# Rounding and splitting each weight chunk in two halves, the front half in the middle of a projection

## The chip, the cores and the metric

The kernel runs on one core of a Trainium2 chip (trn2). The metric is the device time of one execution in microseconds; less is better. The time before is 3312.91 us, the median of three runs (3312.38 to 3314.21).

## What is computed

One inference step of a two-layer decoder trunk: layer 0 mixes tokens with an mLSTM matrix memory, layer 1 with a Mamba-2 scan, and each is followed by a convolutional feed-forward block. There are 256 prompt tokens and 8 samples of 4 tokens, so T = 288 columns everywhere. Cut to what matters:

```python
for i in range(DEPTH):                      # 2 layers
    hn = _rmsnorm(x, norm_mix[i])
    if i % 2 == 0: out = _mlstm_mixer(hn, ...)   # 8 heads: hn @ a_w_in, chunk scan, @ a_w_out
    else:          out = _mamba_mixer(hn, ...)   # 8 groups: hn @ b_w_in, conv, scan, gated norm, @ b_w_out
    x = x + out
    hn = _rmsnorm(x, norm_ffn[i])
    u = causal_dwconv(hn @ f_w_up[i])            # 2048 -> 11264
    g, val = jnp.split(u, 2, axis=-1)
    x = x + (silu(g) * val) @ f_w_down[i]        # 5632 -> 2048
y = _rmsnorm(x, norm_final)
```

All of it is in float32, and all matrix work runs over weights that are read once from memory.

## The kernel before

**The projections.** Every weight matrix is cut into chunks of 128 output columns by 16 tiles of the contracted axis: a buffer of 128 x 2048 floats (1 MB). The chunks of the down projections have 11 tiles (128 x 1408). There are 482 chunks after each other, numbered by `Count`. A float32 product is made of three faster ones: the weight is rounded to `w_hi` (ScalarE, in the type fp32r), the rest `w_lo = w_raw - w_hi` is made on VectorE, and the input has the same two parts `hn_hi`, `hn_lo`. `gemm` (L398) issues three matmuls for each tile: w_hi by hi (L407), w_hi by lo (L408), w_lo by hi (L409), 48 for a full chunk, 33 for a down chunk.

**The buffers of weights.** `w_raw`, `w_hi` and `w_lo` have two buffers each, and chunk c uses number c mod 2. SyncE loads chunk c when `w_low` tells that chunk c-2 is split (`load`, L338). ScalarE's `split` (L698 to L702) waits for the load and for `chunk_done`: TensorE has finished chunk c-2. VectorE's `split` (L1043 to L1047) waits for ScalarE's. TensorE's `gemm` waits for `w_low` of its chunk. Both splits of chunk c+2 are issued in the step that belongs to chunk c, just behind the instruction that takes the result of chunk c out of PSUM.

**The order of the work** is written out by hand, for each engine apart, as a list of steps; each engine does its list strictly in order and waits on semaphores.

- mLSTM (`a_head`): a head u has 6 chunks, j = 0 to 5. TensorE does `gemm(j)`, then step j of the scan of the head before (`a_mix`). VectorE and ScalarE do `a_mix(j)` first, and then `a_take` (VectorE: the result out of PSUM) and `split` of the chunk two further on. In `a_mix(3)` VectorE makes the normaliser and the head's output `a_h` (L1200 to L1205), and TensorE's `a_mix(3)`, behind `gemm(3)`, waits for it by `a_htmp`. TensorE's `a_mix(1)` waits for ScalarE's copies of keys and values (L804 to L811, `a_kv0_tok`), its `a_mix(4)` for VectorE's first update of the state (L1217, `a_cadd`). The scan of the last head runs beside the first 8 chunks of the output projection in the same way.
- Feed-forward (`ffn`): 44 up chunks and 32 down chunks for each of two halves; `pair` does the convolution and the gate of two chunks, `down` the residual.
- Mamba (`b_group`): a group has 10 chunks, j = 0 to 9; the first six are convolved, the last four are the gate. VectorE's step j is: `b_take` (L1393, L1396), for odd j the six decay instructions of `b_mix(j+1)` (L1450 to L1452), `split`, for odd j `b_weights` (L1461 `b_dec`, L1463 `b_x`), for even j `b_outputs` (L1471 to L1478), and `b_post` (the taps L1405 to L1409, the gate L1411). POOL copies the convolution's edges (L1681), multiplies `b_xw` (L1715) and fades the state `b_s` (L1726). `b_group_norm` (L1482 to L1493) ends the scan of a group; twice in the loop and twice after it an output projection (`out_part`) follows that needs its result `b_out_lo`.

## Time and profile before

| | |
|---|---|
| median of 3 runs | 3312.91 us |
| the profiled execution | 3311.35 us, of which the span 3309.7 us |
| TensorE matmul busy | 3126.7 us (94%), 23228 matmuls |
| VectorE busy | 2109.6 us (64%) |
| ScalarE busy | 1337.5 us (40%) |
| POOL busy | 908.0 us (27%) |
| mean granted TensorE clock | 0.972 |
| DMA | 545.86 MB, mean 165 GB/s |

The program runs through its stages in this order (us of the span, roughly): start 0 to 54, mLSTM to 535, first feed-forward to 1378, the Mamba gate chunk and groups to 2448, second feed-forward to the end. A share of busy time is an average over these; PE, the matrix engine, is full in some and not in others.

### The profile page before, as it was taken

Reading aid. Unit: us, or ns where it says so; the run is one execution under the profiler, and the core shown is the slowest. Engines: PE = TensorE matmul, PEld = TensorE weight load, DVE = VectorE, ACT = ScalarE, POOL = GpSimd, SP = SyncE. Lnnn points to the kernel's source line nnn. Section 1 sums busy time; section 2 is a strip of 40 time slices with the busy share of each in tenths; the row PEclk is TensorE's granted clock in tenths of the full one; section 3 lists DMA queues with packets and bytes.
Section 4 is the critical chain, followed back from the end, with each engine's and each line's share of the span. In section 5 each row is a group of like instructions: output and inputs, shape, how many; then the busy total and the mean of one; then the engine's idle time right before and its main releaser. Section 6 shows DMA issues by size and latency. Waiting matters only on the chain.

```text
span 3309.7 us, 63483 instructions
## 1 busy us (share of the span) xinstructions
PE 3126.7 (94%) x23228; PEld 3056.7 (92%) x23228; DVE 2109.6 (64%) x3130; ACT 1337.5 (40%) x1741; POOL 908.0 (27%) x1139
## 2 busy tenths in 40 slices
PE   7999999999999999998888888988899999999997
PEld 7999999999999999988788887987799999999997
DVE  5655567676457775567775676676677774476744
ACT  5333335444334444443443343343354443344432
POOL 2110113322012331224541443343432320023221
PEclk9999999999999999999898999999899999999999
DMA  5455454444454444535444444444544445544444
GB/s 202 156 185 180 154 178 166 165 165 150 162 173 165 164 153 165 181 131 195 159 155 164 159 168 160 162 175 160 181 158 164 161 154 165 176 165 165 157 158 143
DMA packets 91404, 545.86 MB, mean 165 GB/s; under 512 B 11688, under 2 KB 12528, under 8 KB 43904
## 3 DMA queue, kind: packets, MB, share of 16 engines
q1 hardware_dynamic: 71872, 466.98, 41.7%
q0 software_dynamic: 19392, 76.98, 6.3%
q8 instruction: 92, 1.51, 0.2%
q14 instruction: 48, 0.39, 0.0%
HBM read 510.92 MB, written 32.99 MB: 164 GB/s over the span
## 4 chain that ended last, share of the span: by engine, by line
PE 74%; DVE 7%; issue 6%; ACT 4%; POOL 4%; DMA 3%; DVEq 0%; POOLq 0%; ACTq 0%; SPq 0%
PE ps L407 24%; PE ps L409 23%; PE ps L408 23%; PE ps L414 3%; ACT w_hi L702 2%; DMA b_s<-b_s_in 2%; POOL b_s L1726 1%; POOL b_xw L1715 1%; DVE b_u L1407 1%; DVE w_lo L1047 1%; DVE b_s L1478 1%; DVE b_u L1409 1%; DVE b_u L1405 1%; POOL b_new L1681 0%; DVE work L1489 0%
## 5 line engine op out<-in xcount | busy, mean ns | idle before, releaser
L407 PE MATMUL ps<-hn_hi,w_hi 128*128 128x288 f32 x4896 | 1475.8, 301 | 30.2 <-DVE w_lo L1047 16.8
L408 PE MATMUL ps<-hn_lo,w_hi 128*128 128x288 f32 x4896 | 1459.4, 298 | 0.0
L409 PE MATMUL ps<-hn_hi,w_lo 128*128 128x288 f32 x4896 | 1454.1, 297 | 0.0
L1047 DVE TENSOR_TENSOR w_lo<-w_raw,w_hi 128x2048 fp32r<-128x2048 f32 (+1 forms) x482 | 1027.8, 2132 | 567.9 <-ACT w_hi L702 567.9
L702 ACT ACTIVATE w_hi<-w_raw 128x2048 fp32r<-128x2048 f32 (+1 forms) x482 | 857.9, 1780 | 1056.9 <-PE ps L409 1047.0
L407 PEld LDWEIGHTS ps<-hn_hi,w_hi 128*128 128x128 f32 x4896 | 934.6, 191 | 41.5 <-issue 22.3
L409 PEld LDWEIGHTS ps<-hn_hi,w_lo 128*128 128x128 f32 x4896 | 936.4, 191 | 0.0
L408 PEld LDWEIGHTS ps<-hn_lo,w_hi 128*128 128x128 f32 x4896 | 935.3, 191 | 1.0
L1644 POOL COPY f_new<-f_pad 128x2 f32 x176 | 238.5, 1355 | 1074.0 <-ACT f_u L879 1074.0
L407 PE MATMUL ps<-act_hi,w_hi 128*128 128x288 f32 x1408 | 413.8, 294 | 5.0 <-DVE w_lo L1047 4.7
L408 PE MATMUL ps<-act_lo,w_hi 128*128 128x288 f32 x1408 | 415.4, 295 | 0.0
L409 PE MATMUL ps<-act_hi,w_lo 128*128 128x288 f32 x1408 | 415.0, 295 | 0.0
L407 PEld LDWEIGHTS ps<-act_hi,w_hi 128*128 128x128 f32 x1408 | 264.7, 188 | 6.9 <-issue 6.8
L408 PEld LDWEIGHTS ps<-act_lo,w_hi 128*128 128x128 f32 x1408 | 264.7, 188 | 0.0
L409 PEld LDWEIGHTS ps<-act_hi,w_lo 128*128 128x128 f32 x1408 | 264.5, 188 | 0.0
L1563 POOL TENSOR_TENSOR sumsq<-sumsq,work 128x288 f32<-128x288 f32 x80 | 119.4, 1493 | 312.3 <-ACT work L717 290.5
L407 PE MATMUL ps<-b_out_hi,w_hi 128*128 128x288 f32 x512 | 159.6, 312 | 29.6 <-DVE b_out_lo L1493 29.6
L1681 POOL COPY b_new<-b_pad 128x3 f32<-128x3 f32 x48 | 102.1, 2128 | 295.7 <-ACT b_u L944 295.7
L882 ACT ACTIVATE act_hi<-f_act 128x288 f32 (+1 forms) x88 | 39.2, 446 | 317.4 <-DVE f_act L1327 317.4
L408 PE MATMUL ps<-b_out_lo,w_hi 128*128 128x288 f32 x512 | 155.9, 304 | 0.0
L409 PE MATMUL ps<-b_out_hi,w_lo 128*128 128x288 f32 x512 | 155.6, 304 | 0.0
L1726 POOL TENSOR_TENSOR b_s<-b_s,b_fade 128x1024 f32<-128x1024 f32 x32 | 90.6, 2830 | 161.3 <-DMA b_s<-b_s_in 151.0
(286 smaller groups left out, 3247.8 us busy)
## 6 DMA issues: line engine op xcount, KB each, us to landing
w_raw<-wf_up_in SPq DMA_DIRECT2D x176, 1024.0 KB, 4.9
w_raw<-wf_down_in SPq DMA_DIRECT2D x128, 704.0 KB, 4.0
w_raw<-wb_in_in SPq DMA_DIRECT2D x80, 1024.0 KB, 4.9
w_raw<-wa_in_in SPq DMA_DIRECT2D x48, 1024.0 KB, 4.9
w_raw<-wb_out_in SPq DMA_DIRECT2D x32, 1024.0 KB, 4.9
w_raw<-wa_out_in SPq DMA_DIRECT2D x16, 1024.0 KB, 4.9
b_sT<-b_sT_in POOLq DMA_DIRECT2D x32, 512.0 KB, 5.1
b_s<-b_s_in POOLq DMA_DIRECT2D x32, 512.0 KB, 5.5
```

The source lines that it names most:

```text
L407: nc.tensor.matmul(out, w_hi[:, s, col], hi[:, t, :], start=first and k == 0, stop=False)
L408: nc.tensor.matmul(out, w_hi[:, s, col], lo[:, t, :], start=False, stop=False)
L409: m = nc.tensor.matmul(out, w_lo[:, s, col], hi[:, t, :], start=False, stop=end)
L414: return nc.tensor.matmul(out, lhs, rhs, start=start, stop=stop, skip_group_check=True)
L702: A(w_hi[:, c.base % 2, 0:cols], w_raw[:, c.base % 2, 0:cols], ACT.Copy).then_inc(w_high, 1)
L882: A(act_hi[:, Count(par).add(i, 2).value, :], f_act[:, par, :], ACT.Copy).then_inc(f_ahi, 1)
L1047: TT(w_lo[:, s, 0:cols], w_raw[:, s, 0:cols], w_hi[:, s, 0:cols].bitcast(F32), ALU.subtract).then_inc(w_low, 1)
L1405: STT(out, pad[:, 1:BP - 2], w(1), out, ALU.mult, ALU.add).then_inc(b_taps, 1)
L1563: G.tensor_tensor(sumsq[:], sumsq[:], work[:, buf, :], ALU.add).then_inc(sq_added, 1)
L1644: G.tensor_copy(f_new[:, n.value, 0:2], f_pad[:, s, TP:TP + 2])
L1681: G.tensor_copy(b_new[:, j, 0:3], b_pad[:, j % 2, TP:TP + 3])
L1726: G.tensor_tensor(b_s[:], b_s[:], dec, ALU.mult).then_inc(b_decayed, 1)
```

## The change

Each chunk is split in two halves: columns 0 to 1023 (`FRONT`, 8 of the 16 or 11 tiles) and the rest. A new semaphore `front_done` is raised by the last matmul of a chunk's eighth tile. ScalarE's `front(c)` waits for it (instead of `chunk_done`) of chunk c-2, and `back(c)` waits for `chunk_done` as before. `w_high` and `w_low` now count halves. `gemm` waits for the front half at its start and for the back half before tile 8.

In every step `back` of chunk c+2 stands where `split` stood, and `front` of chunk c+3 is put at the step's end. In the first head and group (where no scan runs beside) and at the norms, it has places of its own. The output of the feed-forward pair moves into its second chunk's step, ahead of `front`. TensorE gets a few more waits on `res_added` that hold back the reuse of PSUM banks.

```diff
+FRONT = CH // 2
@@ SyncE
-                wait(sp, w_low, c.plus(-1))
+                wait(sp, w_low, c.plus(-1).times(2))
@@ TensorE, gemm
-                wait(pe, w_low, c.plus(1))
+                if at == 0:
+                    wait(pe, w_low, c.times(2).plus(1))
                 for k, t in enumerate(tiles):
+                    if at + k == FRONT // P:
+                        wait(pe, w_low, c.times(2).plus(2))
...
+                    if at + k == FRONT // P - 1:
+                        m.then_inc(front_done, 1)
@@ ScalarE
-            def split(c, cols=CH):
+            def front(c):
                 wait(act, raw_landed[c.base % 2], c.half().plus(1).times(16))
+                wait(act, front_done, c.plus(-1))
+                A(w_hi[:, c.base % 2, 0:FRONT], w_raw[:, c.base % 2, 0:FRONT], ACT.Copy).then_inc(w_high, 1)
+            def back(c, cols=CH):
                 wait(act, chunk_done, c.plus(-1))
-                A(w_hi[:, c.base % 2, 0:cols], w_raw[:, c.base % 2, 0:cols], ACT.Copy).then_inc(w_high, 1)
+                A(w_hi[:, c.base % 2, FRONT:cols], w_raw[:, c.base % 2, FRONT:cols], ACT.Copy).then_inc(w_high, 1)
@@ ScalarE, a_head
                     if mixed is not None:
                         a_mix(mixed, 1 - p, j)
-                    split(u.times(6).plus(C_AIN + j + 2))
+                    back(u.times(6).plus(C_AIN + j + 2))
...
                     a_post(u, p, j)
+                    front(u.times(6).plus(C_AIN + j + 3))
@@ VectorE, a_head
                     if not (mixed is None and j == 0):
-                        split(u.times(6).plus(C_AIN + j + 2))
+                        back(u.times(6).plus(C_AIN + j + 2))
                     if mixed is None:
                         gates(j)
+                    if not (mixed is None and j == 5):
+                        front(u.times(6).plus(C_AIN + j + 3))
@@ VectorE, b_group
-                    split(c.plus(j + 2))
+                    back(c.plus(j + 2))
...
                     if mixed is None:
                         gates_b(j)
+                    if j < 9:
+                        front(c.plus(j + 3))
                 if mixed is None:
                     dve.wait_ge(gb_done, 1)
                     own.link(V.memset(b_rows[:, 1, :], 0.0))
                 else:
                     b_group_norm(mixed, 1 - p)
+                front(c.plus(9 + 3))
```

**VectorE in an mLSTM head**, steps 2 and 3: the take of chunk 2, the copy `a_ys` into `a_rows`, the split, and then `a_mix(3)`. Before:

```order
L1241 SCALAR_TENSOR_TENSOR a_io<-ps,rstd 128x288 [waits chunk_done,a_steps]
L1233 COPY a_rows<-ps 128x256 [waits a_yraw]
L121 REGISTER_ALU
L1047 TENSOR_TENSOR w_lo<-w_raw,w_hi 128x2048 [waits w_high]
L1200 SCALAR_TENSOR_TENSOR sumsq<-ps,sumsq 128x288 [waits a_v1_tok,a_num]
L121 REGISTER_ALU
L1201 TENSOR_TENSOR sumsq<-sumsq,ps 128x288 [waits a_steps]
L121 REGISTER_ALU
L1202 RECIPROCAL sumsq<-sumsq 128x288 [waits a_steps]
```

And now (L1294, L1286, L1082 and L1253 to L1258 are the same instructions by the line numbers of the changed kernel):

```order
L1294 SCALAR_TENSOR_TENSOR a_io<-ps,rstd 128x288 [waits chunk_done]
L1286 COPY a_rows<-ps 128x256 [waits a_yraw]
L122 REGISTER_ALU
L1082 TENSOR_TENSOR w_lo<-w_raw,w_hi 128x1024 [waits w_high]
L122 REGISTER_ALU
L1082 TENSOR_TENSOR w_lo<-w_raw,w_hi 128x1024 [waits w_high]
L1253 SCALAR_TENSOR_TENSOR sumsq<-ps,sumsq 128x288 [waits a_v1_tok,a_num]
L122 REGISTER_ALU
L1254 TENSOR_TENSOR sumsq<-sumsq,ps 128x288 [waits a_steps]
L122 REGISTER_ALU
L1255 RECIPROCAL sumsq<-sumsq 128x288 [waits a_steps]
```

The second of the two half splits is `front` of chunk 5, and its `w_high` comes from an instruction of ScalarE that waits for the front half of `gemm(3)`; the first instruction of `a_mix(3)` (`sumsq<-ps,sumsq`) now stands behind it.

**ScalarE in an mLSTM head**, from step 0 to step 1: the split, then the copies of keys and values of `a_mix(1)`. Before:

```order
L702 ACTIVATE w_hi<-w_raw 128x2048 [waits chunk_done,raw_landed1,ga_done]
L804 ACTIVATE a_kw<-ps,a_wcol 128x128 [waits a_kv0]
L804 ACTIVATE a_kw<-ps,a_wcol 128x128
L805 ACTIVATE a_kw<-ps,a_wcol 32x128
L807 ACTIVATE a_k<-ps,a_wcol 32x128 x2
L809 ACTIVATE a_v<-ps 32x128 x2
L810 ACTIVATE a_vt<-ps 128x2x128
L811 ACTIVATE a_vt<-ps 32x128
```

And now:

```order
L716 ACTIVATE w_hi<-w_raw 128x1024 [waits chunk_done]
L711 ACTIVATE w_hi<-w_raw 128x1024 [waits front_done,raw_landed0]
L829 ACTIVATE a_kw<-ps,a_wcol 128x128 [waits a_kv0]
L829 ACTIVATE a_kw<-ps,a_wcol 128x128
L830 ACTIVATE a_kw<-ps,a_wcol 32x128
L832 ACTIVATE a_k<-ps,a_wcol 32x128 x2
L834 ACTIVATE a_v<-ps 32x128 x2
L835 ACTIVATE a_vt<-ps 128x2x128
L836 ACTIVATE a_vt<-ps 32x128
```

The half split that waits for `front_done` stands ahead of all of `a_mix(1)`.

**VectorE in a Mamba group**, an odd step between its take and its taps. Before:

```order
L1412 SCALAR_TENSOR_TENSOR b_io<-work,b_u 128x32
L1393 TENSOR_TENSOR b_pad<-ps,rstd 128x256 [waits b_prefix,chunk_done]
L1394 TENSOR_TENSOR b_pad<-ps,rstd 128x8x4
L1450 SCALAR_TENSOR_TENSOR b_dec<-ps,b_nac,future 128x256 [waits b_yst,b_rowsr]
L1451 SCALAR_TENSOR_TENSOR b_dec<-ps,b_nac,future 128x128
L1452 SCALAR_TENSOR_TENSOR b_dec<-ps,b_nac,future 32x32
L1450 SCALAR_TENSOR_TENSOR b_dec<-ps,b_nac,future 128x256
L1451 SCALAR_TENSOR_TENSOR b_dec<-ps,b_nac,future 128x128
L1452 SCALAR_TENSOR_TENSOR b_dec<-ps,b_nac,future 32x32
L1047 TENSOR_TENSOR w_lo<-w_raw,w_hi 128x2048 [waits w_high]
L1461 TENSOR_TENSOR b_dec<-b_dec,b_cb 128x832 [waits b_dexp,b_cbx_out]
L1463 TENSOR_TENSOR b_x<-b_xw,b_x 32x128 [waits b_xhigh]
```

And now:

```order
L1471 SCALAR_TENSOR_TENSOR b_io<-work,b_u 128x32
L1082 TENSOR_TENSOR w_lo<-w_raw,w_hi 128x1024 [waits w_high]
L1452 TENSOR_TENSOR b_pad<-ps,rstd 128x256 [waits b_prefix,chunk_done]
L1453 TENSOR_TENSOR b_pad<-ps,rstd 128x8x4
L1509 SCALAR_TENSOR_TENSOR b_dec<-ps,b_nac,future 128x256 [waits b_yst,b_rowsr]
L1510 SCALAR_TENSOR_TENSOR b_dec<-ps,b_nac,future 128x128
L1511 SCALAR_TENSOR_TENSOR b_dec<-ps,b_nac,future 32x32
L1509 SCALAR_TENSOR_TENSOR b_dec<-ps,b_nac,future 128x256
L1510 SCALAR_TENSOR_TENSOR b_dec<-ps,b_nac,future 128x128
L1511 SCALAR_TENSOR_TENSOR b_dec<-ps,b_nac,future 32x32
L1082 TENSOR_TENSOR w_lo<-w_raw,w_hi 128x1024 [waits w_high]
L1520 TENSOR_TENSOR b_dec<-b_dec,b_cb 128x832 [waits b_dexp,b_cbx_out]
```

One half of the split went out from between the decays and `b_dec`; it stands ahead of the take, behind the gate of the step before.

## Rows read from the trace of the kernel before

**Rows 1.** Windows: stretch, length, busy of PE, PEld, DVE, ACT, POOL; clock; DMA.

```profile
100.00:500.00 400.00, 400.00 (x2948) 385.60 (x2947) 238.78 (x344) 144.14 (x211) 48.84 (x44) 1.00 0.50 173
1400.00:2400.00 1000.00, 869.01 (x6420) 820.06 (x6419) 680.07 (x1071) 388.23 (x583) 396.80 (x471) 0.92 0.47 164
```

**Rows 2.** Waits of PE over the whole span: us in total, times, longest.

```profile
PE ps L414 <- DVE b_x L1463: 40.4, 21, 3.4
PE ps L407 <- DVE b_out_lo L1493: 29.6, 16, 6.7
PE ps L414 <- DVE b_dec L1461: 24.3, 16, 5.1
PE ps L407 <- DVE w_lo L1047: 21.5, 10, 6.7
...
PE ps L414 <- DVE b_xdt L1380: 5.5, 1, 5.5
```

**Rows 3.** Lines by form: shapes, count, busy us, mean ns, idle before.

```profile
L1047 DVE TENSOR_TENSOR w_lo<-w_raw,w_hi 128x2048 fp32r<-128x2048 f32 x362 | 832.7, 2300 | 375.2 <-ACT w_hi L702 375.2
L1047 DVE TENSOR_TENSOR w_lo<-w_raw,w_hi 128x1408 fp32r<-128x1408 f32 x120 | 195.1, 1625 | 192.8 <-ACT w_hi L702 192.8
L702 ACT ACTIVATE w_hi<-w_raw 128x2048 fp32r<-128x2048 f32 x362 | 692.1, 1912 | 738.4 <-PE ps L409 733.4 <-DMA w_raw<-wa_gate_in 4.1
L702 ACT ACTIVATE w_hi<-w_raw 128x1408 fp32r<-128x1408 f32 x120 | 165.8, 1382 | 318.5 <-PE ps L409 313.6 <-DMA w_raw<-wf_down_in 4.9
```

**Rows 4.** Timeline of an mLSTM head: start us, us, instruction.

```profile
199.85 0.38 PE L407 MATMUL ps<-hn_hi,w_hi 128*128 128x288 f32 x1
...
200.05 0.46 DVE L1200 SCALAR_TENSOR_TENSOR sumsq<-ps,sumsq 128x288 f32<-128x288 f32 x1 [1.10 <-PE ps L414]
...
203.81 0.82 DVE L1205 TENSOR_TENSOR work<-ps,a_io 128x288 f32<-128x288 f32 x2
...
206.33 0.38 PE L414 MATMUL ps<-a_vt,a_kw 128*128 128x256 f32 x1
...
210.96 1.26 DVE L1217 SCALAR_TENSOR_TENSOR a_c<-a_c,a_wi,ps 128x256 f32<-128x256 f32 x3
...
230.46 0.63 ACT L804 ACTIVATE a_kw<-ps,a_wcol 128x128 f32<-128x128 f32 x2 [0.18 <-issue]
...
232.79 0.25 ACT L811 ACTIVATE a_vt<-ps 32x128 f32<-32x128 f32 x1
```

**Rows 5.** Window behind a gap of PE of 3.85 us.

```profile
1394.00:1398.00 4.00, 3.42 (x14) 3.45 (x15) 3.46 (x6) 2.24 (x2) 0.49 (x1) 0.50 0.67 217
```

**Rows 6.** Timeline of VectorE at the first Mamba chunks.

```profile
1392.21 2.23 DVE L1047 TENSOR_TENSOR w_lo<-w_raw,w_hi 128x2048 fp32r<-128x2048 f32 x1
```

**Rows 7.** Timeline of a group's end, ahead of an output projection.

```profile
1768.50 1.92 ACT L702 ACTIVATE w_hi<-w_raw 128x2048 fp32r<-128x2048 f32 x1 [2.98 <-PE ps L409]
...
1770.45 2.29 DVE L1047 TENSOR_TENSOR w_lo<-w_raw,w_hi 128x2048 fp32r<-128x2048 f32 x1 [1.42 <-ACT w_hi L702]
```

**Rows 8.** Timeline of two steps of a Mamba group, VectorE, then POOL.

```profile
1593.39 0.28 DVE L1463 TENSOR_TENSOR b_x<-b_xw,b_x 32x128 fp32r<-32x128 f32 x1 [2.68 <-ACT b_x L986]
...
1597.96 2.29 DVE L1047 TENSOR_TENSOR w_lo<-w_raw,w_hi 128x2048 fp32r<-128x2048 f32 x1 [0.84 <-ACT w_hi L702]
...
1614.22 0.28 DVE L1463 TENSOR_TENSOR b_x<-b_xw,b_x 32x128 fp32r<-32x128 f32 x1 [2.64 <-ACT b_x L986]
...
1598.43 3.58 POOL L1726 TENSOR_TENSOR b_s<-b_s,b_fade 128x1024 f32<-128x1024 f32 x1 [4.85 <-DMA b_s<-b_s_in]
...
1608.37 3.26 POOL L1681 COPY b_new<-b_pad 128x3 f32<-128x3 f32 x1 [2.85 <-ACT b_u L944]
```

**Rows 9.** Timeline at a seventh chunk of a group, POOL and VectorE.

```profile
1641.71 1.89 POOL L1726 TENSOR_TENSOR b_s<-b_s,b_fade 128x1024 f32<-128x1024 f32 x1 [4.35 <-DMA b_s<-b_s_in]
...
1641.73 4.02 DVE L1047 TENSOR_TENSOR w_lo<-w_raw,w_hi 128x2048 fp32r<-128x2048 f32 x1 [0.90 <-ACT w_hi L702]
```

**Rows 10.** Waits of PE from 800 to 850 us, a feed-forward's turn to down.

```profile
PE ps L407 <- DVE w_lo L1047: 1.1, 1, 1.1
```

More of the change, by code:

```diff
@@ L721, in down, with pair @@
             def down(c0, tiles_done, sq0, last=False, k=None):
-                def pair(i, tail):
+                def pair(i, tail, first=False):
                     for j in range(2):
@@ L727, in pair @@
                             ahead = tail and j == 1
+                            early = first and j == 0
                             if not (ahead and last):
-                                split(c0.plus(j * 2 + q + 2).add(i, 4), CH if ahead else DCH)
-                        if sq0 is not None:
-                            new_tile(j, Count(j).add(i, 2), tiles_done.plus(j + 1).add(i, 2), sq0.plus(j).add(i, 2), k)
-                with act.Fori(0, KT // 2 - 1) as i:
-                    pair(i, False)
+                                back(c0.plus(j * 2 + q + 2).add(i, 4), CH if ahead else DCH)
+                            if early:
+                                front(c0.plus(j * 2 + q + 3).add(i, 4))
+                            if q == 1 and sq0 is not None:
+                                new_tile(j, Count(j).add(i, 2), tiles_done.plus(j + 1).add(i, 2), sq0.plus(j).add(i, 2), k)
+                            if not (early or last and tail and 2 * j + q > 0):
+                                front(c0.plus(j * 2 + q + 3).add(i, 4))
+                pair(0, False, True)
+                with act.Fori(0, KT // 2 - 2) as i:
+                    pair(i + 1, False)
                 pair(KT // 2 - 1, True)
@@ L740, in out_part @@
                     for m in range(2):
-                        split(c.plus(m + 2).add(i, 2))
+                        back(c.plus(m + 2).add(i, 2))
                         for e in range(2):
@@ L745, in out_part @@
                                 new_tile(e, t, t.plus(added + 1), t.plus(sq), k)
-            split(Count(0))
+                        front(c.plus(m + 3).add(i, 2))
+            front(Count(0))
+            back(Count(0))
             act.wait_ge(norm_w_in, 16)
@@ L752, in _ @@
                 input_high(0, t)
-            split(Count(1))
+            front(Count(1))
+            back(Count(1))
             for t in range(KT):
@@ L757, in _ @@
                 if t == KT // 2:
-                    split(Count(2))
+                    front(Count(2))
+                    back(Count(2))
+            front(Count(3))
             act.wait_ge(consts_in, N_CONSTS)
@@ L851, in _ @@
                     a_mix(Count(7), 1, j)
-                split(Count(C_AOUT + j + 2))
+                back(Count(C_AOUT + j + 2))
+                front(Count(C_AOUT + j + 3))
             out_part(Count(C_AOUT + C_PART), KT, KT, 1)
@@ L896, in _ @@
             ffn(0, C_F0, EA_F0, ED_F0, 1)
-            split(Count(C_BGATE + 2))
+            back(Count(C_BGATE + 2))
             norm(2)
+            front(Count(C_BGATE + 3))
             def gates_b(j):
@@ L1041, in _, with low_part, front, back @@
             STT, TT, TS_ = V.scalar_tensor_tensor, V.tensor_tensor, V.tensor_scalar
-            def split(c, cols=CH):
-                wait(dve, w_high, c.plus(1))
+            def low_part(c, cols):
                 s = c.base % 2
-                TT(w_lo[:, s, 0:cols], w_raw[:, s, 0:cols], w_hi[:, s, 0:cols].bitcast(F32), ALU.subtract).then_inc(w_low, 1)
+                TT(w_lo[:, s, cols], w_raw[:, s, cols], w_hi[:, s, cols].bitcast(F32), ALU.subtract).then_inc(w_low, 1)
+            def front(c):
+                wait(dve, w_high, c.times(2).plus(1))
+                low_part(c, slice(0, FRONT))
+            def back(c, cols=CH):
+                wait(dve, w_high, c.times(2).plus(2))
+                low_part(c, slice(FRONT, cols))
             def norm(k, between=None):
@@ L1075, in four @@
                         if not (ahead and last):
-                            split(c0.plus(n + 2).add(i, 8), CH if ahead else DCH)
+                            back(c0.plus(n + 2).add(i, 8), CH if ahead else DCH)
                         if q == 1 and k is not None:
                             input_low(k, Count(j).add(i, 4))
+                        if not (last and tail and n >= 5):
+                            front(c0.plus(n + 3).add(i, 8))
                 four(0, False, FIRST_DOWN)
@@ L1091, in out_chunk @@
                     then()
-                split(c.plus(2))
+                back(c.plus(2))
                 for e in range(2):
@@ L1095, in out_chunk @@
                         input_low(k, t.plus(e))
+                if ahead:
+                    front(c.plus(3))
             def out_part(c, n0, k=None):
@@ L1100, in out_part @@
                         out_chunk(c.plus(m).add(i, 2), n0, m, Count(2 * m, (i, 4)), k)
-            split(Count(0))
+            front(Count(0))
+            back(Count(0))
             dve.wait_ge(norm_w_in, 16)
@@ L1105, in _ @@
                 input_low(0, Count(t))
-            split(Count(1))
+            front(Count(1))
+            back(Count(1))
             dve.wait_ge(consts_in, N_CONSTS)
@@ L1118, in _ @@
             V.memset(a_two[:].bitcast(F32), 0.0).then_inc(ga_high, 1)
-            split(Count(2))
+            front(Count(2))
+            back(Count(2))
+            front(Count(3))
             row = lambda n: a_rows[0:8, n, :]
@@ L1300, in pair @@
                             if ahead:
-                                norm(k, lambda: split(c.plus(2)))
+                                norm(k, lambda: back(c.plus(2)))
                             wait(dve, chunk_done, c.plus(1))
```

59 lines of the change are left out of this document (39 added, 20 removed).

## The prediction

> **What bounds the kernel now.** The windows say where TensorE (PE) has room. From 100 to 500 us, the mLSTM stage, PE is busy 400.00 of 400 us at a granted clock of 1.00; from 1400 to 2400 us, the Mamba stage, it is busy 869.01 of 1000 at 0.92 [rows 1]. The reader is to see two kinds of stage. In the first nothing can be gained and anything that makes PE wait is lost in full. In the second 131 us are idle, and a clock of 0.92 means that about 160 of 1000 us ran at the lower of the two levels (1.2 instead of 2.4 GHz).
>
> The waits of PE name the causes [rows 2]. The split itself, `w_lo`, has 21.5 us in 10 waits. The long ones of the Mamba stage are for `b_x` (40.4), `b_out_lo` (29.6), `b_dec` (24.3) and once for `b_xdt` L1380 (5.5): instructions of VectorE that stand in its list behind a split. So the change can give back up to 21.5 us by itself, and more where the shorter `back` lets VectorE reach those others sooner.
>
> The lines by form give the prices [rows 3]. VectorE takes 2300 ns for 2048 columns and 1625 for 1408, that is 1.055 ns a column, so 1024 columns take 2300 - 1080 = 1220 ns. ScalarE takes 1912 and 1382 ns, 0.828 a column: 1024 take 1064 ns. A half costs VectorE 1.22 us and ScalarE 1.06; both halves together 0.14 and 0.22 us more than before. 482 chunks make that 67 and 104 us of more work. It lies on engines that are 64% and 40% busy, beside a projection of 6.4 us, and I cost it at nothing but where I name it below. PE's second wait and the new `front_done` I cost at nothing too: the waits at a chunk's start leave no gap in the first window, where 2948 matmuls fill it.
>
> **Term 1, the mLSTM stage: what is queued behind the new wait.** `front` of chunk j+3 stands at the end of step j on ScalarE and VectorE, and waits until PE is halfway through the projection of chunk j+1. In an mLSTM head the scan's step `a_mix(j+1)` stands behind it on both engines (the first two places that the order shows). Before, it stood behind a split that only needed chunk j.
>
> Take `a_mix(3)` [rows 4]. PE starts the projection of chunk 3 at 199.85. VectorE starts L1200 at 200.05, ends L1205 at 204.63, and PE takes up its own `a_mix(3)` at 206.33: 1.7 us to spare. Now the front half of that projection ends after 24 matmuls, 3.35 us after its start (48 take 6.4; the last one runs 0.3 us). ScalarE's front ends at +4.45, VectorE's at +5.7, and L1200 starts at about 205.45, so 5.4 us later. The rest of the chain takes the same 4.6 us and ends at 210.05. PE stands still for 3.7 us.
>
> Two smaller ones by the same sum. ScalarE's copies for `a_mix(1)` run from 230.46 to 233.04 [rows 4], 2.6 us; behind the front they start 4.4 us after the projection's start and end at +7.0, PE wants them at +6.5 (206.33 less 199.85): 0.5 us. The first update of the state (L1217, two of the three instructions of the row, 0.85 us, and some 0.3 us of small ones ahead) now ends at +6.9: 0.4 us. Sum of a head 4.6 us, and eight heads run their scan so (seven in the heads behind them, the last in the output projection): 37 us.
>
> The clock falls too. Behind a gap of 3.85 us in a full stretch PE's four next microseconds were granted 0.50 [rows 5], so they did two microseconds' work. I take 1.9 us for each of the eight long stalls: 15 us. **Term 1 is +52 us** (ends: 30, if only the long stall comes and the clock holds; 60).
>
> **Term 2, the waits for the split itself.** At the start the longest wait of the 21.5 is 6.7 us; VectorE's front of that chunk is ready about 1.9 us earlier (1.07 as a half, 0.4 since it now stands ahead of a take, 0.5 since the norm's chain ahead of it begins sooner): -1.9. At each turn from up to down projections PE waits 1.1 us [rows 10], four times; now the front is rounded a chunk earlier and the tail of VectorE's last pair is shorter by 1.07: -4.5. At the first Mamba chunks VectorE waits for an output to land before it splits from 1392.21 [rows 6], and PE waits 3.8 us for it. The front of that chunk is now made before that wait, inside the last down projection, and the back is ready at 1393.4, when PE is not yet halfway: the 3.8 us go, and with them some 2 us of low clock; against that the next chunk's front comes behind the norm, at 1397.9, 0.9 us late. -5. A wait of 1.6 at the sixth or seventh chunk goes (-1.6), and the 5.5 us for L1380 shrink by 1.9, as in term 3: in all **-15 us** (-10 to -18).
>
> **Term 3, the Mamba stage.** At the end of a group VectorE waits for ScalarE's split, from 1768.50, and its own runs from 1770.45 to 1772.74 [rows 7], ahead of the group's norm and of `b_out_lo`. Halves make this 0.85 + 1.07 = 1.9 us shorter. Three output projections wait for it: -5.6; a fourth, behind the last scan, is bound by a POOL transfer that starts 1.07 sooner: -1.1. The same 1.9 us shorten the start of the next group; but there the front comes back ahead of the take of chunk 1 (it waits 0.5 for ScalarE and takes 1.1), and only the shorter back remains at `b_dec`: -1.4 a group.
>
> Inside a group VectorE's own list is the bound: from one `b_x` to the next are 20.83 us [rows 8]. The list gets 0.3 us longer by the halves and 0.9 by two waits for ScalarE's front, and loses a wait of 0.84 for its split. The wait for `b_x`, 2.64, hangs on POOL's copy, which ends only when VectorE's run of instructions does (3.26 us at 1608.37). So +0.3 an interval, twice a group, and -0.6 at the seventh chunk, where the shorter back lets `b_outputs` start earlier. -1.4 + 0.6 - 0.6 = -1.4 a group, seven groups: -10. **Term 3 is -16 us.** Ends: +8, if each interval gets 0.6 longer and the groups' starts give nothing; -45, if POOL's copy slips in ahead of the back (0.9 an interval) and the clock comes back with the idle time.
>
> How POOL and VectorE share is the open point. The fade of `b_s` at 1598.43 took 3.58 us and ended 1.8 us after the `w_lo` beside it [rows 8]; where the fade started first, at 1641.71, `w_lo` took 4.02 us [rows 9] instead of 2.29. From this I take that a fade and a half split cost the same time together in either order, and gain nothing. The Trainium skill ("SBUF — State Buffer", Who interferes with whom) says that the shared port pair is an exclusive lock for a whole instruction, and that the one that starts first has it. By that rule a half holds POOL off for 1.2 us only, and where the half comes first the update of the state starts 0.36 us sooner in each of 14 intervals; the sum would be 5 us lower. The rows show both orders, so the trace agrees with the lock; which order comes now no row shows.
>
> **The sum.** +52 - 15 - 16 = +21. The profiled execution took 3311.35 us (span 3309.7), 1.6 us less than the median of the runs, so I add to the median: 3312.9 + 21 = 3334 us.
>
> **The rivals.** One: the stall does not come, or is made up, and the kernel is faster. The mechanism is the Mamba stage: it would have to give back over 44 us of its 131 idle ones for a gain of 0.2% against term 1 at its full size (52 - 15 - 44 = -7); at -60, when POOL's copy gets ahead of each back and the clock stays up, the time is 3290. For it: each gap of 3 us there brings low clock with it. Against: VectorE's list does not get shorter, and it is the bound. I add here the case that ScalarE and VectorE do not come late in the mLSTM stage, 3281; the order speaks against it. Chance 0.13.
>
> Two: the two sides cancel. The stalls of 3.7 us come but the clock holds (37), and the Mamba stage gives 22: 37 - 15 - 22 = 0, 3313 us. Chance 0.08.
>
> Three: the Mamba stage loses as well, because the front stands ahead of the take in a list that is already late: +8 instead of -16, and the time is 3358. Chance 0.12.
>
> **How the numbers follow.** My forecast, slower by 10 to 35 us, has 0.67 and its own range from 3323 to 3348. Slower by over 0.2% (6.6 us, about what a measurement of this kernel can tell from no change) is forecast and rival three: 0.79; within 0.2% 0.08; faster 0.13. The range that should hold it 8 times in 10 leaves out rival one and reaches to rivals two and three: 3310 to 3358.
>
> **What would show it.** In the changed profile: eight waits of PE of 3 to 4 us for `work` (the last of L1205) between 60 and 540 us, a clock under 1.00 in that stage, and 96% or less of PE busy there; no wait for `w_lo` at the turns to down and at 1394; four gaps of about 4.7 us instead of 6.6 before the Mamba output projections. If PE is still busy 400 of 400 us from 100 to 500, term 1 is wrong and the kernel is faster. If the Mamba stage is over 5% shorter, term 3 is.

## The result and the profile after

| | before | after |
|---|---|---|
| median of the runs | 3314.21 us (3312.38 to 3315.93, 5 runs) | 3330.71 us (3328.71 to 3332.31, 5 runs) |
| span of the profiled execution | 3309.7 us | 3329.6 us |

The ratio is 1.0051, with a 95% interval of 1.004 to 1.0062: the change makes the kernel slower by 0.5%, 16.5 us where 21 were forecast. The sum came out nearly right; its three terms did not, and their errors cancelled.

The windows of the changed kernel (the columns of [rows 1]: stretch, length, busy of PE, PEld, DVE, ACT, POOL, clock, DMA share, GB/s):

```profile
100.00:500.00 400.00, 369.05 (x2469) 349.09 (x2468) 214.45 (x333) 128.59 (x230) 38.42 (x33) 0.91 0.41 146
1400.00:2400.00 1000.00, 900.09 (x6776) 853.73 (x6774) 714.27 (x1202) 433.81 (x714) 307.92 (x475) 0.95 0.51 173
```

The mLSTM stage, full before, now has 31 idle us in 400 and a clock of 0.91: in that stretch PE does 2469 matmuls instead of 2948. The Mamba stage has 100 idle us in 1000 instead of 131, at 0.95 instead of 0.92.

Waits of PE over the whole span (us in total, times, longest), which answer to [rows 2]:

```profile
PE ps L420 <- DVE b_dec L1520: 36.3, 18, 4.6
PE ps L420 <- DVE work L1258: 29.8, 8, 3.8
PE ps L420 <- DVE b_s L1537: 29.1, 20, 3.4
PE ps L411 <- DVE b_out_lo L1552: 23.3, 16, 5.3
PE ps L411 <- DVE w_lo L1082: 12.6, 4, 6.4
...
PE ps L420 <- DVE b_x L1522: 8.9, 14, 1.3
PE ps L420 <- DVE b_xdt L1439: 4.5, 1, 4.5
...
PE ps L441 <- ACT a_vt L836: 3.4, 8, 0.5
PE ps L420 <- DVE a_c L1270: 2.3, 8, 0.3
```

New are `work`, `a_vt` and `a_c`, eight times each. `w_lo` has lost 9 us. Of the Mamba stage's waits, `b_x` fell from 40.4 to 8.9 us, while `b_dec` rose from 24.3 to 36.3 and `b_s` from 18.1 to 29.1.

The halves by form, which answer to [rows 3] (count | busy us, mean ns | idle before):

```profile
L1082 DVE TENSOR_TENSOR w_lo<-w_raw,w_hi 128x1024 fp32r<-128x1024 f32 x844 | 1055.5, 1251 | 719.1 <-ACT w_hi L711 656.3 <-ACT w_hi L716 59.9
L1082 DVE TENSOR_TENSOR w_lo<-w_raw,w_hi 128x384 fp32r<-128x384 f32 x120 | 66.8, 557 | 2.3 <-ACT w_hi L716 2.3
L711 ACT ACTIVATE w_hi<-w_raw 128x1024 fp32r<-128x1024 f32 x482 | 508.9, 1056 | 661.5 <-PE ps L413 632.0 <-DMA w_raw<-wf_down_in 13.5 <-DMA w_raw<-wa_in_in 7.8
```

The prices were right: 1251 and 1056 ns a half, against 1220 and 1064 forecast.

To see where time goes, take the start of the same matmul in both traces (both have all 23228 in one order) and subtract. The table holds run minus before, in us, worked out from the starts in each trace. Matmuls 240 to 3600 are the mLSTM stage, to 9600 the first feed-forward, 10400 to 16800 nearly all Mamba groups. Each row is one execution, up to 4.1 us off the median of its run (e1), so a difference of a few microseconds between two rows says little.

| run | 240 | 3600 | 9600 | 10400 | 16800 | last | over the groups |
|---|---|---|---|---|---|---|---|
| the change | -3.6 | +71.1 | +66.4 | +59.7 | +24.1 | +19.9 | -35.5 |
| e1_scan_first | -4.3 | -4.3 | -9.0 | -15.7 | -55.3 | -59.6 | -39.6 |
| e2_one_step | -3.9 | +5.8 | +1.1 | -5.6 | -40.5 | -44.8 | -35.0 |
| e4_mamba_late | -3.7 | +70.7 | +66.0 | +59.3 | +30.9 | +26.7 | -28.4 |
| e7_mamba_whole | -3.8 | +70.8 | +66.1 | +59.4 | +41.4 | +37.2 | -17.9 |
| e5_two_pieces | +0.6 | +0.6 | +1.2 | -5.1 | +12.2 | +12.8 | +17.4 |
| e6_quarter | -2.9 | +14.6 | +9.9 | +4.2 | -32.1 | -36.4 | -36.3 |
| e13_pool_order | +0.5 | +0.5 | +0.5 | -0.3 | -40.4 | -40.4 | -40.1 |
| e14_scan_pool | -3.7 | -3.7 | -8.4 | -15.1 | -78.7 | -82.6 | -63.6 |

So the change loses 74.6 us in the mLSTM stage (52 forecast) and gains 35.5 over the groups (16 forecast by term 3, and 3.5 of term 2 that lie there).

### The profile page after: what moved, and what is told of

Its sections match the earlier page's. It is cut to its first block, busy times and chain, and to the rows that moved or that the text cites. A ratio compares the mean times of both kernels' runs of the same rounds, so it can differ in the third digit from the quotient of the medians.

```text
span 3329.6 us, 65389 instructions
## 1 busy us (share of the span) xinstructions
PE 3147.9 (95%) x23228; PEld 3073.3 (92%) x23228; DVE 2168.7 (65%) x3612; ACT 1441.9 (43%) x2223; POOL 578.9 (17%) x1139
## 4 chain that ended last, share of the span: by engine, by line
PE 70%; DVE 9%; issue 6%; DMA 5%; POOL 5%; ACT 4%; DVEq 0%; POOLq 0%; ACTq 0%; SPq 0%
PE ps L411 22%; PE ps L412 22%; PE ps L413 22%; DMA b_s<-b_s_in 4%; PE ps L420 3%; ACT w_hi L711 2%; POOL b_xw L1780 2%; DVE w_lo L1082 1%; POOL b_s L1791 1%; DVE b_u L1466 1%; DVE b_s L1537 1%; DVE b_u L1468 1%; DVE b_u L1464 1%; DVE work L1548 0%; DVE sumsq L1543 0%
## 5 line engine op out<-in xcount | busy, mean ns | idle before, releaser
L1082 DVE TENSOR_TENSOR w_lo<-w_raw,w_hi 128x1024 fp32r<-128x1024 f32 x964 | 1117.4, 1165 | 721.4 <-ACT w_hi L711 656.3
L711 ACT ACTIVATE w_hi<-w_raw 128x1024 fp32r<-128x1024 f32 x482 | 508.9, 1056 | 661.5 <-PE ps L413 632.0
L716 ACT ACTIVATE w_hi<-w_raw 128x1024 fp32r<-128x1024 f32 (+1 forms) x482 | 445.5, 924 | 414.3 <-PE ps L413 400.5
L1709 POOL COPY f_new<-f_pad 128x2 f32 x176 | 55.4, 315 | 1247.4 <-ACT f_u L907 1247.4
L911 ACT ACTIVATE act_hi<-f_act 128x288 f32 (+1 forms) x88 | 39.1, 445 | 224.6 <-DVE f_act L1384 224.6
L1628 POOL TENSOR_TENSOR sumsq<-sumsq,work 128x288 f32<-128x288 f32 x80 | 74.5, 932 | 351.7 <-ACT work L731 329.5
L907 ACT ACTIVATE f_u<-f_pad,f_conv 128x304 f32<-128x304 f32 x176 | 112.2, 637 | 44.7 <-DVE f_pad L1362 44.7
```

Of the source, the lines that this page charges most:

```text
L711: A(w_hi[:, c.base % 2, 0:FRONT], w_raw[:, c.base % 2, 0:FRONT], ACT.Copy).then_inc(w_high, 1)
L716: A(w_hi[:, c.base % 2, FRONT:cols], w_raw[:, c.base % 2, FRONT:cols], ACT.Copy).then_inc(w_high, 1)
L907: A(f_u[:, s, 0:FP - 2], f_pad[:, s, 0:FP - 2], ACT.Identity, bias=w(3), scale=w(0)).then_inc(f_tap0, 1)
L911: A(act_hi[:, Count(par).add(i, 2).value, :], f_act[:, par, :], ACT.Copy).then_inc(f_ahi, 1)
L1082: TT(w_lo[:, s, cols], w_raw[:, s, cols], w_hi[:, s, cols].bitcast(F32), ALU.subtract).then_inc(w_low, 1)
L1628: G.tensor_tensor(sumsq[:], sumsq[:], work[:, buf, :], ALU.add).then_inc(sq_added, 1)
```

## The experiments

All times are medians; each ratio is to runs of the kernel before on the same chip.

### e1_scan_first: what stands behind the new wait

```diff
 def a_head(u, p, mixed):            # on ScalarE and on VectorE
     ...
         a_mix(mixed, 1 - p, j)
+        front(u.times(6).plus(C_AIN + j + 2))
     ...
-    front(u.times(6).plus(C_AIN + j + 3))
```

> The change with one thing moved: in the mLSTM stage the front of a chunk stands behind the scan's step a_mix instead of ahead of it, on ScalarE and VectorE. Theory (what is queued behind the new wait costs the 75 us between matmuls 240 and 3200): the eight waits for work, a_vt and a_c go, the clock stays at 1.00 from 100 to 500 us, and the time is 3331 - 75 = 3256 us. Rival (the halves themselves, more instructions and more turns at the shared port, cost that stage its time): the stage keeps half of its loss or more, and the time is over 3290.

Measured: 3255.85 us (3251.74 to 3261.15), ratio 0.9835 (0.9822 to 0.9849). The windows of this run:

```profile
100.00:500.00 400.00, 400.00 (x2951) 385.97 (x2950) 261.11 (x395) 154.88 (x265) 52.17 (x46) 1.00 0.50 173
```

PE is busy for all of the 400 us again, with the halves and the mid-projection wait still there. The whole loss of that stage comes from the order in which `front` and `a_mix` stand; the rival, a price of the halves themselves, falls. The version beats both kernels.

### e2_one_step: the stall and the clock

The edit of e1 for step 3 of the scan alone.

> As the run before, but only step 3 of the scan is put ahead of the front; the waits of 0.4 (a_vt) and 0.3 us (a_c) stay. It separates the stall from the clock. Theory (the clock falls behind a wait of 3.7 us and not behind 0.4): the stage keeps 8 x 0.7 = 6 us, and the time is 3262. Rival (short waits also bring the low clock, and are worth as much of it as the long one): the stage keeps 30 us or more, 3286 and above.

Measured: 3266.98 us (3261.99 to 3268.11), ratio 0.9862 (0.9847 to 0.9877). The waits that it keeps:

```profile
PE ps L441 <- ACT a_vt L836: 3.5, 8, 0.5
PE ps L420 <- DVE a_c L1276: 2.3, 8, 0.3
```

The stage loses 5.8 + 3.9 = 9.7 us in the table, 5.8 of it these waits; the other 3.9 are half a microsecond a head, at a granted clock of 1.00 from 60 to 540 us. That lies between the two expectations, far nearer to the first. Of the change's 74.6 us, then, some 65 belong to the eight long stalls, 8.1 each, of which 3.7 are the wait. The windows of the changed kernel behind one of them, and the same stretch before:

```profile
109.90:119.20 9.30, 9.28 (x33) 8.59 (x34) 2.42 (x4) 1.39 (x3) 0.00 (x0) 0.50 0.33 113
```

```profile
109.90:119.20 9.30, 9.30 (x67) 9.09 (x68) 5.35 (x10) 2.82 (x4) 0.00 (x0) 1.00 0.32 113
```

For 9.3 us behind the wait PE ran at the lower level (0.50, 1.2 GHz) and did 33 matmuls; in the same 9.3 us of before it did 67. Taken matmul by matmul, this stretch is 4.3 us longer than before, more than the wait itself. All eight stalls look so (9.2 to 9.4 us until the matmuls follow each other at the old pace, 4.2 to 4.3 us lost in each).

### e6_quarter: the stall follows the front's size

```diff
-FRONT = CH // 2
+FRONT = CH // 4
```

> The change with FRONT = 512 columns (4 tiles of 16) instead of 1024. It tests the sum of the stall: the front's tiles end 12 matmuls after the projection's start instead of 24 (1.6 us earlier), ScalarE's front takes 0.42 and VectorE's 0.54 us less, so a_mix(3) starts 2.6 us earlier and the eight waits for work shrink from 3.7 to 1.2 us (1.0 to 1.5); those of 0.4 and 0.3 us for a_vt and a_c go. If the clock falls only behind a long wait, the mLSTM stage loses 10 us instead of 75; if it falls behind 1.2 us as well, 10 + 8 x 4.4 = 45. In the Mamba stage the back is 0.54 us longer, some 28 times: 5 to 15 us lost. Time 3331 - 65 + 10 = 3276, or 3310 with the low clock. Rival (the stall doesn't follow the front's size): waits of 3 us and more, 3331.

Measured: 3272.44 us (3267.93 to 3275.33), ratio 0.9873 (0.9858 to 0.9888); 3276 was expected.

```profile
PE ps L420 <- DVE work L1258: 9.3, 8, 1.2
```

The wait is 1.2 us, as the sum said, and `a_vt` and `a_c` are gone: the way in which the stall was worked out holds. The stage loses 17.5 us: 9.3 of waits, 6.1 of clock, and 2.1 in small pieces around the waits. The clock fell behind four of the eight waits only: at each of these a stretch at 0.50 begins 1.7 to 2.3 us behind the wait's end, lasts until 5.3 to 5.9 us behind it and costs 1.5 us (from 209.3 to 212.8 us the granted clock is 0.51). Behind the four others it stays at 1.00 (so from 104 to 114 us, around the first). Neither form of the expectation, 10 us with no low clock or 45 with it behind each wait, fits fully. In the groups the longer back cost nothing that shows (-36.3 against -35.5), and that part of the expectation was wrong.

### e5_two_pieces: the halves alone

```diff
-TT(w_lo[:, s, 0:cols], w_raw[:, s, 0:cols], w_hi[:, s, 0:cols].bitcast(F32), ALU.subtract).then_inc(w_low, 1)
+TT(w_lo[:, s, 0:CH // 2], w_raw[:, s, 0:CH // 2], w_hi[:, s, 0:CH // 2].bitcast(F32), ALU.subtract)
+TT(w_lo[:, s, CH // 2:cols], w_raw[:, s, CH // 2:cols], w_hi[:, s, CH // 2:cols].bitcast(F32),
+   ALU.subtract).then_inc(w_low, 1)
```

> The kernel before, with VectorE's split in two instructions, back to back; nothing else. Theory B (short holds let POOL's copy in): PE's wait for b_x falls from 40 to under 20 us and the time is 3314 - 20 = 3294 or less. Theory A (the order makes the gain): b_x stays at 40, each split takes 0.14 us longer, and the time is 3314 to 3318.

Measured: 3324.53 us (3322.47 to 3326.84), ratio 1.004 (1.0025 to 1.0056).

```profile
PE ps L414 <- DVE b_x L1465: 40.8, 20, 3.4
```

Theory B falls: two instructions back to back leave the waits for `b_x` where they were. The time is over what theory A gave as well: the groups lose 17.4 us. The fixed price of a second instruction is only a part of that. 103 splits lie there; where nothing disturbs them, the pair takes 2.36 us from its start to its end against 2.29, which makes 7 us. But all 103 together take 281 us instead of 239, and most of the difference comes from POOL. VectorE, then POOL, in this run:

```profile
1597.53 1.23 DVE L1047 TENSOR_TENSOR w_lo<-w_raw,w_hi 128x1024 fp32r<-128x1024 f32 x1 [0.84 <-ACT w_hi L702]
1598.68 2.92 DVE L1048 TENSOR_TENSOR w_lo<-w_raw,w_hi 128x1024 fp32r<-128x1024 f32 x1
...
1597.87 2.65 POOL L1728 TENSOR_TENSOR b_s<-b_s,b_fade 128x1024 f32<-128x1024 f32 x1 [5.08 <-DMA b_s<-b_s_in]
```

The fade of `b_s` was let in between the two halves, and the second half took 2.92 us instead of 1.23. This happened 17 times; in four more the fade had started first and the first half took 2.6 to 3.0 us. The fades are shorter for it (69.6 us in all instead of 90.6). So a cut split does let POOL's fade in, and it costs VectorE time; the copy ahead of `b_xw` it does not let in. Of the 42 us that VectorE's list got longer, 17.4 came out at the end. The -5.1 at matmul 10400 is not the halves' either: the transfer `fconv_out`, for which VectorE waits ahead of that split, landed 3.9 us after its issue here and 8.2 in the trace of before, and the gap of PE at 1394 did not come.

### e4_mamba_late and e7_mamba_whole: which part of the change gains

In the Mamba groups, on both engines:

```diff
 for j in range(10):
     b_take(u, p, c, j)
     ...
+    if j > 0:
+        front(c.plus(j + 2))
     back(c.plus(j + 2))
     ...
-    if j < 9:
-        front(c.plus(j + 3))
```

and in e7_mamba_whole besides, for these fronts:

```diff
-wait(act, front_done, c.plus(-1))
+wait(act, chunk_done, c.plus(-1))
```

> The change, but in the Mamba groups both halves stand where the whole split stood, behind the take; only the front at a group's end stays early. Theory A (the Mamba stage gained because the front is made ahead of the take and only a back stands between the take and b_dec, b_x): nearly all of its 35 to 43 us come back, and the time is 3331 + 33 = 3364. Theory B (it gained because halves hold POOL off for a shorter time, wherever they stand): the waits for b_x stay near 9 us, and the time is 3331 to 3338.

> As e4_mamba_late (3340 us), and in the Mamba groups the front waits for the whole chunk before it, as the back does: two halves, one behind the other, on both engines, and no buffer half given free in the middle of a projection. Theory C (what gained in e4 is that ScalarE has rounded the front before VectorE comes to it, so that VectorE no longer waits 0.84 us for it at each step): the gain of 28 us between matmuls 10400 and 16800 shrinks to under 10, and the time is 3358 or more. Theory D (it is that the two engines work on the halves in parallel, VectorE on the front while ScalarE rounds the back): the gain stays over 20, and the time is 3348 or less.

Measured: e4 3339.88 us (3337.97 to 3341.66), ratio 1.0088 (1.0072 to 1.0103), and e7 3345.75 us (3344.57 to 3348.49), ratio 1.0097 (1.0082 to 1.0113). Neither of the expectations A and B holds for e4: its time, 9 us over the change (12 by the ratios), is near B's, but the waits for `b_x` are back:

```profile
PE ps L420 <- DVE b_x L1522: 35.8, 19, 3.4
...
PE ps L420 <- DVE b_dec L1520: 28.5, 16, 4.0
...
PE ps L420 <- DVE b_s L1537: 9.3, 9, 2.1
```

Read with the table, the gain of 35.5 us has three layers. Halves at the old place, with no buffer half freed in the middle of a projection (e7), gain 17.9, between what theories C and D gave and nearer to D: against e5 this is 35 us better, and what it adds over e5 is that ScalarE rounds in halves too, so that VectorE subtracts the front while ScalarE rounds the back (theory D), and the early fronts at the groups' ends; POOL also holds up fewer splits (12 halves of over 1.5 us in the groups, 27 in e5). Freeing the half early, for ScalarE alone, adds 10.5 (e4 against e7), and the front's new place ahead of the take 7.1. These last two are not well told apart: the profiled execution of e7 was the slowest of its runs and that of e4 the fastest, and by the medians, each against before on its own chip, the steps are 4.0 and 11.6 us. Together they are 16 to 18. How the 17.9 divide between the overlap and the groups' ends was not tried.

What a caught copy looks like in e4, on POOL and VectorE (start us, us, instruction, idle before and what ended it):

```profile
1658.96 3.24 POOL L1746 COPY b_new<-b_pad 128x3 f32<-128x3 f32 x1 [2.94 <-ACT b_u L975]
...
1662.99 1.12 POOL L1780 TENSOR_TENSOR b_xw<-b_xdt,b_end 128x128 f32<-128x128 f32 x3
```

```profile
1658.88 2.34 DVE L1082 TENSOR_TENSOR w_lo<-w_raw,w_hi 128x1024 fp32r<-128x1024 f32 x2
1661.14 1.01 DVE L1520 TENSOR_TENSOR b_dec<-b_dec,b_cb 128x832 f32<-128x832 f32 x1
```

A copy of 3 columns, 0.18 us elsewhere, takes 3.24 us: it ends with VectorE's third instruction (1662.20 and 1662.15), and got in at neither of the two joints. `b_xw`, which makes `b_x`, stands behind it. This is the row of before at 1608.37 [rows 8] again, with halves.

### e13_pool_order: the same chain, without the change

The kernel before, on POOL only; `post()` is the copies `b_new` and the prefix of `b_pad`:

```diff
 for j in range(10):
-    b_post(u, p, j)
-    if j < 5:
-        b_fill(u, j + 1)
+    behind = mixed is not None and j in (1, 3, 5)
+    if not behind:
+        post()
     ...
-        b_mix(mixed, 1 - p, j + 1)
+        b_mix(mixed, 1 - p, j + 1, post if behind else None)   # called behind b_xw
```

> The kernel before, with one thing moved on POOL: in the Mamba groups' steps 1, 3 and 5 the copies b_new and the prefix of b_pad stand behind b_xw instead of ahead of it. In the trace of before the copy b_new (mean 2.13 us, 3.3 to 3.9 where it starts at the split) holds up b_xw, and b_xw holds up b_x, for which PE waits 40.4 us. Theory (this chain of POOL is a bound of its own there, and the change gained by freeing it): the waits for b_x fall under 15 us, part of it comes back at b_dec and b_s, and the time is 3313 - 15 = 3298 (3285 to 3306). Rival (VectorE's list is the bound, and b_x only the place where it shows): b_dec and b_s take over what b_x loses, 3310 to 3316.

Measured: 3268.12 us (3263.94 to 3270.91), ratio 0.9862 (0.9847 to 0.9877), 30 us better than the theory's own figure. `b_x` is no longer among PE's waits:

```profile
PE ps L414 <- DVE b_s L1478: 34.5, 21, 2.4
PE ps L407 <- DVE b_out_lo L1493: 28.6, 16, 6.7
PE ps L414 <- DVE b_dec L1461: 23.3, 14, 5.1
```

POOL and VectorE in this run, at the step that answers to 1608.37 [rows 8]:

```profile
1600.26 1.12 POOL L1715 TENSOR_TENSOR b_xw<-b_xdt,b_end 128x128 f32<-128x128 f32 x3
1602.51 0.19 POOL L1681 COPY b_new<-b_pad 128x3 f32<-128x3 f32 x1 [1.14 <-ACT b_u L944]
1602.64 0.20 POOL L1682 COPY b_new<-b_pad 128x24 f32<-128x24 f32 x1
1602.78 3.56 POOL L1670 COPY b_pad<-b_old 128x24 f32<-128x24 f32 x1
```

```profile
1605.26 1.01 DVE L1461 TENSOR_TENSOR b_dec<-b_dec,b_cb 128x832 f32<-128x832 f32 x1
1606.30 0.52 DVE L1463 TENSOR_TENSOR b_x<-b_xw,b_x 32x128 fp32r<-32x128 f32 x1
```

A copy is still caught, for 3.56 us, but now nobody waits for it: `b_xw` ran before VectorE's run began, and `b_x` follows `b_dec` at once, where it was 2.64 us late. So the chain through POOL was a bound of its own, and my rival for this run, that `b_dec` and `b_s` would take the gain over, falls: `b_s` took 16 of the 40 us, `b_dec` none. The one move is worth 45 us, by itself more than the change gains anywhere.

### e14_scan_pool: both

> e1_scan_first (3256 us) with the same move on POOL. There PE waits only 8.7 us for b_x, so little is left: those go, the fade of b_s starts earlier too, and of its 21 us some 5 to 10 go: 3256 - 10 = 3246. Rival (the fade now falls on VectorE's run and holds it up): 3256 or more.

Measured: 3228.56 us (3225.56 to 3232.65), ratio 0.9747 (0.9734 to 0.976), the fastest version found, 27 us under e1 (29 by the ratios) where I expected 10. From 1400 to 2400 us:

```profile
1400.00:2400.00 1000.00, 910.52 (x6898) 865.69 (x6897) 749.88 (x1248) 448.01 (x747) 333.82 (x497) 0.95 0.51 175
```

PE did 6898 matmuls in that stretch, against 6420 before. Its waits for `b_x` were only 8.7 us in e1, so the wait that is named is not all that POOL's order costs: with `b_x` earlier VectorE's whole list moves up.

### e8, e9, e11, e12: other places and sizes, from e1

e8_back_behind, VectorE in the groups:

```diff
-    back(c.plus(j + 2))
-    ...
     if mixes and not even:
         b_outputs(mixed, 1 - p, j + 1)
+    back(c.plus(j + 2))
```

e9_even_late moves the front of the even steps to the same place.

> e1_scan_first (3256 us), and on VectorE, in the Mamba groups' even steps, the back stands behind b_mix(1) and b_outputs instead of ahead of them; PE needs it only in the middle of the chunk after next. If VectorE's list is what PE waits for at b_s (21 us, 17 waits), b_outputs comes 1.2 us earlier at 28 places: the waits for b_s fall to under 10 us, and the time is 3256 - 14 = 3242. Rival: POOL's fade or its transfer is what b_s waits for, and the time stays at 3256 (3250 to 3262).

> As e8_back_behind, and on VectorE the fronts of the even steps stand directly ahead of the back, behind the take and b_outputs; ScalarE's stay early. In e4 the waits for b_s were 9 us with late fronts, and with early ones 21 to 29: if the early front ahead of the even take is what delays b_outputs, this gives another 5 to 10 us, 3235. Rival: the late front pushes the end of the step and with it the next b_x, as in e4 (35.8 instead of 8.9 us of waits), and the time is over 3250.

Measured: 3265.66 us (3264.68 to 3269.38), ratio 0.9856 (0.9841 to 0.9871), and 3293.95 us (3285.09 to 3296.94), ratio 0.9938 (0.9925 to 0.9952): by the ratios 7 and 34 us slower than e1, where 14 and 21 us less were expected; what came in e9 is its rival. PE's waits in e9:

```profile
PE ps L420 <- DVE b_dec L1526: 81.7, 26, 6.1
...
PE ps L420 <- DVE b_s L1543: 5.9, 7, 1.3
```

The waits for `b_s` fell in e9, as expected (from e1's 21.2; in e8 only to 19.4, where under 10 was expected), and `b_dec`'s went from 39.1 to 53.9 (e8) and 81.7. `b_outputs` waits for POOL's fade and its transfer (VectorE's waits for the fade are 38 us in e1, 48 in e8, 85 in e9), and the split behind it now inherits that wait, and the next step with it. It is the mLSTM fault of this change once more, made by me.

> e1_scan_first (3256 us) with FRONT = 512 columns. In the mLSTM stage nothing waits for the front any more, so its size should not count there; in the Mamba stage e6_quarter gained as much as the change did (36 us between matmuls 10400 and 16800). Time 3256 (3252 to 3260). Rival (the back, 0.54 us longer, stands in the list that bounds): 3265 and more.

Measured: 3259.24 us (3258.37 to 3259.74), ratio 0.9838 (0.9823 to 0.9853), as expected the same as e1. Once nothing waits for the front, its size does not matter here.

> e1_scan_first (3256 us), and on VectorE, at the last step of the three groups that an output projection follows, the norm stands ahead of the front, the back and b_post instead of behind them. If these are what delays b_out_lo (waits of 5.0 to 5.2 us), the norm's chain starts 2.0 us earlier; ScalarE's square root comes behind its own take of the same chunk, 0.8 us earlier at most, so each of the three waits shrinks to 4.4 us: 3256 - 3 = 3253. Rival (the late front and back make the projection after next wait): 3260 and more.

Measured: 3255.35 us (3251.08 to 3257.36), ratio 0.9823 (0.9808 to 0.9838). In this run the norm writes the tile `work` before step 9's gate has read ScalarE's tanh from it, so that part is not the reference's. The longest wait for `b_out_lo` is 4.3 us instead of 5.2, as worked out, and the time does not differ from e1's: `b_s` has 30.6 us of waits instead of 21.2.

## Why the prediction was right, and where it was not

**The direction and the stall: right.** "PE stands still for 3.7 us" measured 3.70 to 3.77 us eight times, the smaller waits 0.41 to 0.48 (0.5 forecast) and 0.27 to 0.34 (0.4). All three lie behind the new wait for half of the next projection, as the order showed, and e1 removes them by order alone. The waits sum to 35.5 us, 37 forecast.

**The total: near by luck.** Worked out from the table, term 1 is +75 for +52, term 2 -21 for -15, term 3 -33 for -16: errors of +23, -6 and -17 that nearly cancel.

**Term 1's clock: mis-sized.** "I take 1.9 us for each of the eight long stalls" was worked out from [rows 5], a window of four microseconds, and I read it as if the low clock ended where my window did. In the trace of before the slow pace behind that gap went on to 1399.76, 5.2 us; and in the mLSTM stage it lasted 9.3. Each stall cost 4.2 to 4.3 us of clock, 34 in all instead of 15. With these, 35.5 + 34 = 69.5 of the 74.6 us are accounted for; the rest, 0.6 us a head, is mostly the small losses that e2 shows too (3.9 us, with the clock at 1.00). 60, the upper end, was too low. Why the low clock lasts longer behind these stalls than behind a gap of the same length at 1394, and why it falls behind four of e6's waits and not behind the four others, no run settles.

**Term 2: too small, and in part for other reasons.** At the start 2.9 us were gained from matmul 0 on (1.9 forecast), and 0.6 before it. But the wait of 6.7 us, from which I took the 1.9, shrank by only 0.4 (6.72 to 6.35): that piece of the sum was wrong. The gain came from two waits that I had not counted, one of 4.22 us at 31.20 that became 2.64 and one of 0.46 at 40.25 that went. There is no wait for `w_lo` left at the turns. The two feed-forwards give back 4.7 and 4.2 us (the table from 3600 to 9600, and from 16800 to the last) where 4.5 were forecast for all four turns. The turns gave 1.35 each; the other 3.5 come from some ten other places where PE had gaps of up to 0.3 us that are gone, which I had left out (the clock is 1.00 there in both traces). The first Mamba chunks gave 6.7 (9600 to 10400; 5 forecast), the wait of 1.6 at 1443.52 shrank to 0.5, and the wait for `b_xdt` by 1.0 instead of 1.9. In all about -21 for -15, beyond the end of -18.

**Term 3: mis-sized by a factor of two, in one part.** The output projections were right: the four gaps are 5.25, 5.00, 5.21 and 3.66 us against 6.59, 6.71, 6.56 and 6.05, together 6.8 less (6.7 forecast). The step that failed is "so +0.3 an interval". From one `b_x` to the next, the means over seven groups, before and after, are 20.6 and 20.2, 22.8 and 21.1, 17.5 and 17.1 us. One step of the changed kernel shows why:

```profile
1657.65 1.23 DVE L1082 TENSOR_TENSOR w_lo<-w_raw,w_hi 128x1024 fp32r<-128x1024 f32 x1 [0.42 <-ACT w_hi L711]
...
1660.85 1.20 DVE L1082 TENSOR_TENSOR w_lo<-w_raw,w_hi 128x1024 fp32r<-128x1024 f32 x1
1661.98 1.02 DVE L1520 TENSOR_TENSOR b_dec<-b_dec,b_cb 128x832 f32<-128x832 f32 x1
1664.66 0.28 DVE L1522 TENSOR_TENSOR b_x<-b_xw,b_x 32x128 fp32r<-32x128 f32 x1 [1.67 <-ACT b_x L1017]
```

```profile
1660.32 0.19 POOL L1746 COPY b_new<-b_pad 128x3 f32<-128x3 f32 x1 [3.98 <-ACT b_u L975]
1660.44 0.20 POOL L1747 COPY b_new<-b_pad 128x24 f32<-128x24 f32 x1
1660.58 1.54 POOL L1735 COPY b_pad<-b_old 128x24 f32<-128x24 f32 x1
```

The front does lengthen the list ahead of the take, by 1.6 us, as I had it. But the copies now start ahead of VectorE's run, and the one that is caught takes 1.54 us instead of 3.26; it does not stay to the end of `b_dec`. `b_x` follows `b_dec` after 1.67 us instead of 2.64. I had written that the copy "ends only when VectorE's run of instructions does" and let it stand as a constant, though the change moves both the copy and the run. At the second interval's end the copy, 3.27 us at 1629.86 before, is not caught at all.

```profile
L1681 POOL COPY b_new<-b_pad 128x3 f32<-128x3 f32 x48 | 102.1, 2128 | 295.7 <-ACT b_u L944 295.7
```

```profile
L1746 POOL COPY b_new<-b_pad 128x3 f32<-128x3 f32 x48 | 17.1, 357 | 321.9 <-ACT b_u L975 321.9
```

These are the copy's lines from 1400 to 2400 us, before and after: 102 us of POOL's time became 17. In e4, with both halves behind the take, it is 81. The fades of `b_s`, which collided with the split in the trace of before, are shorter as well (64.5 us in all instead of 90.6); what share each has in the gain was not tried. The end at -45 that I had given for this case named the mechanism ("if POOL's copy slips in ahead of the back"), and the measured -33 (35.5 without the 1.0 of `b_xdt` and the 1.1 of `w_lo` at 1443.52) lies toward it.

**The port.** The Trainium skill ("SBUF — State Buffer", Who interferes with whom) gives an exclusive lock for a whole instruction, with the first starter holding it. The traces agree that a copy waits whole instructions (3.26 us at 1608.37, to the end of `b_dec`); they also show that the end of one does not always let POOL in. In e4 the copy waited through three instructions of VectorE and got in at neither joint. In the changed kernel, at 1660.58, it got in at the joint between the split (end 1662.05) and `b_dec` (start 1661.98). What differs is when ScalarE's exponential, for which `b_dec` waits, was ready: in the changed kernel 0.2 us before the split's end (five caught copies between 1500 and 2000 us, all let in there), in before, e4 and e13 1.2 us or more before it (34 copies of over 3 us, all held to the end of `b_dec`). That would fit if instructions of VectorE that can start at once held the port as one. But e5 speaks against it as a rule: there the fade got in 17 times between two halves of which the second waits for nothing, as a lock for one instruction would have it, while in the same run the copies ahead of `b_xw` were held through both halves and `b_dec` (3.34 to 3.95 us). What lets a POOL instruction in at a joint stays open.

**The rivals.** The first needed 44 us of the Mamba stage against a term 1 of 52; 33 came, and term 1 was 75. Of the second's numbers (37, 15, 22) the 37 of waits was right, but the clock did not hold. The third, a Mamba stage that loses, is refuted. Of the signs named beforehand the eight waits, the low clock, 92% of PE busy in the mLSTM stage and the absence of `w_lo` at the turns and at 1394 came as written; the gaps before the output projections are 5.0 to 5.25 us at three and 3.7 at the fourth, not 4.7 at each.
